# Past attention of the samples by pairs of batches, its pages brought by the sync queue

### What is the reference?

```python
ckv_past = cache_mla_ckv[page_table].reshape(db, -1, KV_LORA)        # 8 x 2048 x 256
krope_past = cache_mla_krope[page_table].reshape(db, -1, ROPE_DIM)   # 8 x 2048 x 64
...
def one_block(blk):                                                  # 16 heads x 4 tokens = 64 rows per batch
    qa, qp, pos = blk
    s = (jnp.einsum('bqhc,bkc->bhqk', qa, ckv).astype(jnp.float32)
         + jnp.einsum('bqhr,bkr->bhqk', qp, kpe).astype(jnp.float32)) * scale
    s = jnp.where(k_pos[None, :] <= pos[:, None], s, -jnp.inf)
    p = jax.nn.softmax(s, axis=-1).astype(ckv.dtype)
    return jnp.einsum('bhqk,bkc->bqhc', p, ckv)
```

### What was edited?

Two batches are worked on together. Their 2 x 64 rows lie in the two halves of the 128 partitions: the products of one batch go to TensorE's columns 0 to 63, those of the other to 64 to 127, alternately. Maximum, exponentials, transposes and sums then work on 128 rows, four times instead of eight. The pool of pages is laid out as two tensors, keys (192 KB a page) and values (128 KB a page). The sync queue brings each page by itself: it loads the page's number from the table in SBUF into a register and issues a DMA with that address, 256 in all. Keys have five slots of four pages, values eight; a key slot is free once its scores are done, a value slot once its values are used. GpSimd no longer takes part. The queries are read in place, and the next weights are loaded after the last pair's keys are used.

```diff
+            def keys(lo, hi):
+                for c in range(lo, hi):
+                    pair_, g, e = c // 8, c % 8 // 2, c % 2
+                    if c >= KSLOTS:
+                        eng.wait_ge(s("keys_used"), (c - KSLOTS) // 2 + 1)
+                    at_ = (2 * pair_ + e) * PAGES + 4 * g
+                    for j in range(4):
+                        page = eng.value_load(pages[0:1, at_ + j:at_ + j + 1], min_val=0, max_val=N_POOL - 1)
+                        eng.dma_start(key_slots[c % KSLOTS][:, j, :], A["pool_keys"][ds(page, 1)].squeeze(0))\
+                            .then_inc(s(f"keys_in{c // 2 % 3}"), 16)
+            def values(pair_):
+                for c in range(8 * pair_, 8 * pair_ + 8):
+                    g, e = c % 8 // 2, c % 2
+                    if pair_ >= 1:
+                        eng.wait_ge(s("values_used"), 4 * (pair_ - 1) + g + 1)
...
+            eng.wait_ge(ring_used, PLAN["end"]["base"] + RING)
+            for pair_ in range(PAIRED):
+                keys(8 * pair_, 8 * pair_ + KSLOTS)
+                if pair_ == 0:
+                    eng.wait_ge(s("mla_out"), 17)
+                values(pair_)
+                keys(8 * pair_ + KSLOTS, 8 * pair_ + 8)
+            eng.wait_ge(s("keys_used"), 4 * PAIRED)
-            eng.wait_ge(s("smla_stored"), NB)
...
-            for G in range(4 * NB):
...
-                for j in range(4):
-                    pg = 4 * G + j
-                    pool.indirect_dma_start(page_slots[G % 6][:, j, :], None, A["pool_rows"],
-                                            bass.IndirectOffsetOnAxis(ap=page_rows[:, pg:pg + 1], axis=0))\
-                        .then_inc(s(f"page_landed{G % 6}"), 16)
...
                 spin(5, 1)
                 for g in range(4):
-                    G = 4 * b + g
-                    page = page_slots[G % 6]
-                    pe.wait_ge(s(f"page_landed{G % 6}"), 64 * (G // 6 + 1))
-                    o = psum[0:64, g, :].rearrange("p (j n) -> p j n", j=4)
+                    n = 4 * p + g
+                    pe.wait_ge(s(f"keys_in{n % 3}"), 128 * (n // 3 + 1))
+                    kv = [key_slots[(2 * n + e) % KSLOTS] for e in range(2)]
                     for c in range(2):
-                        mm(o, q[:, c, :], page[:, :, c * P:(c + 1) * P], start=(c == 0), stop=False)
-                    last = mm(o, q[0:ROPE, 2, :], page[0:ROPE, :, 256:384], start=False, stop=True)
+                        for e in range(2):
+                            mm(psum[64 * e:64 * e + 64, g, :].rearrange("p (j n) -> p j n", j=4), qabs[:, c, 2 * p + e, :],
+                               kv[e][:, :, c * P:(c + 1) * P], start=(c == 0), stop=False, tile_position=(0, 64 * e), skip_group_check=True)
+                    for e in range(2):
+                        last = mm(psum[64 * e:64 * e + 64, g, :].rearrange("p (j n) -> p j n", j=4), qpe[:, 2 * p + e, :],
+                                  kv[e][0:ROPE, :, 256:384], start=False, stop=True, tile_position=(0, 64 * e), skip_group_check=True)
+                    last.then_inc(s("keys_used"), 1)
...
+                    pe.wait_ge(s(f"values_in{g}"), 128 * (p + 1))
                     for j in range(4):
                         pg = 4 * g + j
-                        last = mm(psum[0:64, 7, 0:256], spT[:, pg, :], page_slots[(4 * b + g) % 6][:, j, 384:640], start=(pg == 0), stop=False)
-                    last.then_inc(s("past_used"), 1)
+                        for e in range(2):
+                            last = mm(psum[64 * e:64 * e + 64, 7, 0:256], spT[:, pg, 64 * e:64 * e + 64], value_slots[(8 * p + 2 * g + e) % VSLOTS][:, j, :],
+                                      start=(pg == 0), stop=False, tile_position=(0, 64 * e), skip_group_check=True)
+                    last.then_inc(s("values_used"), 1)
```

More of the change, by code:

```diff
@@ L40 @@
 PAST = PAGES * P
+PAIRED = NB // 2
+KSLOTS, VSLOTS = 5, 8
 MEM = 256
@@ L199, in build @@
         pages = sb("pages", [P, NB * PAGES], I32)
-        page_rows = pages[:, :].bitcast(U32)
         psum = ctx.enter_context(nc.psum_tensor("psum", [P, 8, 512], F32))
@@ L238, in build @@
         memv = region(MEMV, 2, 1024)
-        page_slots = [region(RINGAT + n * 2560, 4, 640) for n in range(4)] + [region(SCR + n * 2560, 4, 640) for n in range(2)]
+        key_slots = [region(RINGAT + n * 1536, 4, 384) for n in range(KSLOTS)]
+        VALUES = RINGAT + KSLOTS * 1536
+        value_slots = [region(VALUES + n * 1024, 4, 256) for n in range(VSLOTS)]
+        SOFT = VALUES + VSLOTS * 1024
+        assert WRING * SLOT <= KSLOTS * 1536 and SOFT + 512 <= SCR + NSCR
         slots = [region(RINGAT + s * SLOT, SLOT) for s in range(RING)]
@@ L279, in build @@
         assert S0 + 1024 + 2048 + 2048 + T <= SCR + NSCR and X0 + 4 * T + 2048 + 512 <= OMLA
[L281 to L288, removed]
+        spT = region(X0, 17, P)
+        os_ = region(X0 + 17 * P, 2, MLA_H * SAMP)
+        ob = region(SOFT, 256)
+        ckvn = region(SOFT + 256, 256)[0:SAMP]
+        assert X0 + 17 * P + 1024 <= X0 + 4 * T + 1024
+        sp = region(PROJ + QA * T, PAST + SAMP)
+        assert PAST + SAMP <= 4 * T
         ones = sb("ones", [P, P])
@@ L434, in _ @@
                     tile("mla", j, i, src, TILE if j % 2 == 0 else 1024)
-            eng.wait_ge(s("smla_stored"), NB)
+            def keys(lo, hi):
[13 more added lines that the diff above has]
+                        eng.wait_ge(s("values_used"), 4 * (pair_ - 1) + g + 1)
+                    at_ = (2 * pair_ + e) * PAGES + 4 * g
+                    for j in range(4):
+                        page = eng.value_load(pages[0:1, at_ + j:at_ + j + 1], min_val=0, max_val=N_POOL - 1)
+                        eng.dma_start(value_slots[c % VSLOTS][:, j, :], A["pool_values"][ds(page, 1)].squeeze(0))\
+                            .then_inc(s(f"values_in{g}"), 16)
+            eng.wait_ge(s("setup_landed"), SETUP)
+            eng.wait_ge(ring_used, PLAN["end"]["base"] + RING)
[6 more added lines that the diff above has]
+            eng.wait_ge(s("keys_used"), 4 * PAIRED)
             def weights(stage, i, src):
@@ L497, in _ @@
                 pool.tensor_tensor(hT[:, k, :], hT[:, k, :], x_scale, ALU.mult).then_inc(s("x_normed"), 1)
-            pool.wait_ge(ring_used, PLAN["end"]["base"] + RING)
-            pool.wait_ge(s("pages_ready"), 1)
-            for G in range(4 * NB):
[L502 to L506, removed]
-                for j in range(4):
-                    pg = 4 * G + j
-                    pool.indirect_dma_start(page_slots[G % 6][:, j, :], None, A["pool_rows"],
-                                            bass.IndirectOffsetOnAxis(ap=page_rows[:, pg:pg + 1], axis=0))\
-                        .then_inc(s(f"page_landed{G % 6}"), 16)
             asked = 0
@@ L851, in _, with turn_out @@
             pe.wait_ge(s("ckvn_stored"), 1)
-            def turn_out(b):
-                pe.wait_ge(s("smla_scaled"), b + 1)
+            def turn_out(p):
+                pe.wait_ge(s("smla_scaled"), p + 1)
                 for c in range(2):
-                    last = nc.tensor.transpose(psum[:, 7, 256 + 64 * c:320 + 64 * c], ob[:, c * P:(c + 1) * P], ident[0:64, 0:64])
+                    last = nc.tensor.transpose(psum[:, 7, 256 + P * c:256 + P * c + P], ob[:, c * P:(c + 1) * P], ident)
@@ L857, in turn_out @@
                 last.then_inc(s("smla_out_turned"), 1)
-            for b in range(NB):
-                q = qs2[b % 2]
-                pe.wait_ge(s("qs_ready"), b + 1)
+            pe.wait_ge(s("qabs_stored"), 48)
+            for p in range(PAIRED):
                 for c in range(2):
-                    mm(psum[0:64, 4, 0:SAMP], q[:, c, :], proj[:, CKV + c, SEQ:T], start=(c == 0), stop=False)
-                mm(psum[0:64, 4, 0:SAMP], q[0:ROPE, 2, :], proj[0:ROPE, KROPE, SEQ:T], start=False, stop=True).then_inc(s("past_scored"), 1)
+                    mm(psum[:, 4, 0:SAMP], qabs[:, c, 2 * p:2 * p + 2, :], proj[:, CKV + c, SEQ:T], start=(c == 0), stop=False)
+                mm(psum[:, 4, 0:SAMP], qpe[:, 2 * p:2 * p + 2, :], proj[0:ROPE, KROPE, SEQ:T], start=False, stop=True).then_inc(s("past_scored"), 1)
@@ L879, in weigh_pages @@
+                    for e in range(2):
+                        last = mm(psum[64 * e:64 * e + 64, g, :].rearrange("p (j n) -> p j n", j=4), qpe[:, 2 * p + e, :],
+                                  kv[e][0:ROPE, :, 256:384], start=False, stop=True, tile_position=(0, 64 * e), skip_group_check=True)
+                    last.then_inc(s("keys_used"), 1)
+                if p >= 1:
+                    turn_out(p - 1)
                 def weigh_pages(g):
-                    pe.wait_ge(s("smla_pT"), 5 * b + g + 1)
@@ L881, in weigh_pages @@
-                    if g == 0 and b >= 1:
-                        pe.wait_ge(s("smla_stored"), b)
+                    pe.wait_ge(s("smla_pT"), 5 * p + g + 1)
+                    if g == 0 and p >= 1:
```

(98 more changed lines are left out.)

### What does the profiler show before the change?

One profiled execution on the slowest core, in us unless ns is written; L12 is line 12 of the kernel. 1 busy time (PEld: TensorE's weight loads), 2 busy tenths in 40 slices (PEclk: granted clock), 3 DMA queues, 4 the chain that ended last, 5 costly groups with the idle time before them and its releaser, 6 DMA issues.

```text
span 4687.6 us, 38157 instructions
## 1 busy us (share of the span) xinstructions
PE 3800.2 (81%) x14058; PEld 2323.9 (50%) x14058; DVE 2809.1 (60%) x3725; ACT 390.3 (8%) x882; POOL 1426.6 (30%) x1249
## 2 busy tenths in 40 slices
PE   9999999999999999999999989999999991000000
PEld 7888756643799675555555446444433330000000
DVE  3233324422000138788777668788965558899998
ACT  1012123321000010000000010000000000000000
POOL 0000100045000003444454436212122226777763
PEclk9999999999899999999999999999999996555555
DMA  4112351046566657999999989999999999999998
GB/s 164 72 66 69 124 207 45 27 140 196 201 242 242 241 190 305 377 391 380 405 421 421 382 336 411 370 398 405 391 406 404 419 419 386 393 410 410 410 411 370
DMA packets 234209, 1413.34 MB, mean 302 GB/s; under 512 B 34704, under 2 KB 35536, under 8 KB 86416
## 3 DMA queue, kind: packets, MB, share of 16 engines
q0 software_dynamic: 138960, 916.70, 48.8%
q1 hardware_dynamic: 81984, 458.79, 25.7%
q10 hardware_dynamic: 13088, 35.50, 2.0%
HBM read 1385.08 MB, written 25.75 MB: 301 GB/s over the span
## 4 chain that ended last, share of the span: by engine, by line
PE 69%; DMA 16%; POOL 5%; issue 5%; DVE 4%; ACT 1%; ACTq 0%; SPq 0%; DVEq 0%; POOLq 0%
PE psum L927 25%; PE psum L584 12%; DMA arena<-in_v,arena 11%; PE psum L1063 8%; DMA arena<-in_u_cols 5%; PE psum L1041 4%; PE psum L1018 4%; DVE psum L1989 3%; POOL arena L539 3%; POOL arena L559 2%; PE psum L992 2%; PE psum L872 1%; PE psum L885 1%; PE psum L964 1%; PE psum L656 1%
## 5 line engine op out<-in xcount | busy, mean ns | idle before, releaser
L927 PE MATMUL psum<-arena 128*128 128x160 f32 (+1 forms) x5120 | 1176.6, 393 | 0.8 <-DVE arena L1686 0.8
L927 PEld LDWEIGHTS psum<-arena 128*128 128x128 f32 x5120 | 836.9, 191 | 340.0 <-DVE arena L1686 0.9
L1989 DVE SCALAR_TENSOR_TENSOR psum<-arena,psum 128x2048 f32<-128x2048 f32 x381 | 897.1, 2355 | 175.3 <-DMA arena<-in_v,arena 166.5
L1063 PE MATMUL psum<-arena 128*128 128x512 f32 x2048 | 915.3, 599 | 30.7 <-DMA arena<-in_u_cols 25.1
L539 POOL DMA_INDIRECT arena<-in_v,arena x544 | 647.7, 1191 | 727.6 <-DVE psum L1989 322.8
L539 POOL DMA_INDIRECT arena<-in_u,arena x288 | 386.6, 1342 | 1380.4 <-DVE arena L1804 619.9
L1063 PEld LDWEIGHTS psum<-arena 128*128 128x128 f32 x2048 | 377.6, 190 | 567.8 <-issue 414.6
L584 PE MATMUL psum<-arena 128*128 128x272 f32 x2432 | 562.0, 392 | 0.9 <-issue 0.9
L584 PEld LDWEIGHTS psum<-arena 128*128 128x128 f32 x2432 | 460.8, 190 | 98.8 <-issue 5.5
L1876 DVE SCALAR_TENSOR_TENSOR arena<-arena,pages 128x2048 f32<-128x2048 f32 x128 | 301.1, 2352 | 70.5 <-DMA arena<-in_v,arena 65.5
L1838 DVE CUSTOM_DVE_ANT_0 arena<-arena 128x2048 f32<-128x2048 f32 x128 | 289.6, 2291 | 60.7 <-DMA arena<-in_u,arena 60.2
(11 more groups left out here) (291 smaller groups left out, 2794.5 us busy)
## 6 DMA issues: line engine op xcount, KB each, us to landing
arena<-in_w_merge SPq DMA_DIRECT2D x160, 1024.0 KB, 5.2
arena<-in_u_cols SPq DMA_DIRECT2D x256, 512.0 KB, 10.4
arena<-in_w_out SPq DMA_DIRECT2D x32, 1024.0 KB, 6.2
arena<-in_w_query SPq DMA_DIRECT2D x32, 1024.0 KB, 5.1
arena<-in_w_proj SPq DMA_DIRECT2D x31, 1024.0 KB, 4.9
products<-arena ACTq DMA_DIRECT2D x32, 512.0 KB, 12.3
arena<-in_v,arena POOLq DMA_INDIRECT x544, 12.1
arena<-in_w_mem_k SPq DMA_DIRECT2D x8, 1024.0 KB, 4.7
```

Of the source, the lines that this page charges most:

```text
L927: last = mm(out, w[:, (off + k) * P:(off + k + 1) * P], src[:, k0 + k, lo:hi], start=(k == 0), stop=(k == n - 1))
L1063: last = mm(psum[:, 4 + DENSE * (b % 2) + t, :], hfT_b[:, k0 + k, t * P:(t + 1) * P], u_tiles[n % 4][:, k, :], start=(k0 + k == 0), stop=( ...
L1989: V.scalar_tensor_tensor(a, four(row), atmp_b[:, t, r:r + 1], a if r else four(x1_b[:, t, :]), ALU.mult, ALU.add).then_inc(s("rows_used"), 1)
```

### What were the times without the change?

| | us |
|---|---|
| time before, median of 3 runs (lowest to highest) | 4688.06 (4686.86 to 4688.97) |
| profiled execution: its own time / its span | 4689.5 / 4687.6 |
| TensorE (PE) busy in the span | 3800.2 (81%) |
| VectorE (DVE) busy | 2809.1 (60%) |
| GpSimd (POOL) busy | 1426.6 (30%) |
| gathers of the pages, 128 DMA issues on GpSimd (L509) | 121.3 |

### Faster or slower?

Slower: a run takes 1.5% more time than it did.

The changed kernel takes 4757.8 us, median of 7 runs (4754.5 to 4763.5), against 4687.5 us before (8 runs): 1.0151 times as long, 95% interval 1.0139 to 1.0162. It is 70 us slower. The profiled execution took 4756.4 us with a span of 4754.6 us, 67.0 us longer than before.

What follows compares the result with a forecast made beforehand. TensorE bounded the old stage; sync-queue page loads were to bound the new: 236 x 0.67 = 158 us plus about 20 gives 178 instead of 213; with 5.4 us, 40 us saved: 4648 us, range 4585 to 4715.

Steps and rivals of the forecast that it cites:

- I take it as long as an issue: 0.67 us per page: Sync queue, attention over the past: unpriced register load taken to equal one issue of 0.33 to 0.34 us, 0.67 together.
- The sum around that step: Attention stage: 236 pages x 0.67 is 158 us, plus about 20 us, gives 178 us in place of 213.
- The tail: End of the attention stage: scoring, softmax and values of the last pair add about 20 us.
- The way to the other side: Register load of 0.7 us or more: 1.04 us per page, stage 265 us, about 4735 us; slower given 0.25.
- The products of two batches overlap: TensorE in the attention stage: if 64-wide column groups overlap, a pair costs little more than a batch; about 106 us back.
- The 4577 us that the prediction gave for TensorE alone: Whole kernel's time if TensorE's work alone set the attention stage's length.
- The wait for the value weights: Before L913, behind the attention: a 5.4 us wait goes, since these loads now follow the last key product.
- The DMA engines: Attention stage's 42 MB need about 140 us at the old gathers' rate; with a costless register load, some 4615 us.

### Why was the prediction wrong?

**The main cause.** The kernel became slower, 4757.8 us for 4687.5, because one queue, the sync engine's, now issues 256 page loads in series (20 of them ahead of the stage), 286 us at 1.10 to 1.12 us each, for a stage that took 213 us before; TensorE waited 159.7 us for keys, where it had waited for none. With constant addresses in place of the ones loaded from the table, and nothing else altered, the changed kernel took 4628.0 us; with constant addresses for the values alone 4674.2 us; with every page still taken from the table, but the values moved to GpSimd's queue, 4646.6 us. The kernel before, altered only so that the sync queue brings its 128 pages by register, took 4686.8 us, as long as before: it is the number of pages on one queue. The prediction said 4648 us, 4585 to 4715 us, faster with a chance of 0.68.

**The step that failed: "I take it as long as an issue: 0.67 us per page".** The prediction multiplied the pages by the cost of one: an issue, and a register load taken to last as long. The issue itself was right, 0.34 us. But the register load was priced as one instruction. The trace shows 268 ns for the load, and behind it 152 ns of register arithmetic, an 18 ns assertion (the bounds given to the load), 42 and 29 ns more to form the address, and about 0.25 us of gaps between six instructions: 0.76 us beside the issue where 0.33 was assumed. The Trainium skill, "Runtime: NRT & Kernel Launch", in the section Instruction fetch mechanics, gives about 200 ns per register for the loads from HBM at launch. No run here shows such a load; the one from SBUF took 268 ns here, only about a third of what a page cost beyond the issue.

**The sum around that step was sound.** It reads: 236 pages after the stage's start, times the cost of a page, and 20 us behind the last page. With 1.10 us it gives 279.6 us for the stage and 66.6 - 5.4 = 61 us of loss, 4749 us; measured, 4757.8. The tail, 20 us in the sum, was 23 us: the last page issued at 1258.1 us, the product behind the stage begun at 1281.2. The way to the other side that the prediction named, a load of 0.7 us or more with 1.04 us per page and 4735 us, is what happened, and it was given too small a chance: a cost that no row priced decided the sign, and the sum broke even at (213 + 5.4 - 20) / 236 = 0.84 us per page.

**The products of two batches overlap: right.** The prediction took it that products of two batches run side by side in TensorE's two column halves. Value products on TensorE's timeline, both at the full clock: first the changed kernel (L911, four pages of each of two batches; 1.00 granted from 1051 to 1066 us), then the kernel before (L885, four pages of one batch; 1.00 granted from 1072 to 1205 us):

```profile
1055.37 1.95 PE L911 MATMUL psum<-arena 128*64 128x256 f32 x16
```

```profile
1090.55 1.94 PE L885 MATMUL psum<-arena 128*64 128x256 f32 x8
```

Sixteen products took 1.95 us; eight took 1.94 before. The Trainium skill, "TensorEngine Tiling (Array Packing)", section Theoretical Speedup, gives up to 2x for a dimension of 64 or less; the trace agrees, with 2.0. TensorE's busy time in the stage fell from 206.6 to 121.8 us, in spite of a lower granted clock. It was worth nothing while the pages set the pace. The 4577 us that the prediction gave for TensorE alone stays untested: TensorE waited for keys in every run by pairs, 33.0 us even with constant addresses.

**The wait for the value weights: right.** The first product behind the stage (L940) waits 0.7 us, for VectorE's last copy of the stage, where 5.4 us of waiting for the weights stood before.

**The DMA engines: right in size.** The prediction allowed 4615 us for a costless register load, with the engines' rate as the limit; with constant addresses it was 4628.0 us. That the engines' rate set this time is not shown: they were used to 77% from 994 to 1165 us, and the sync queue waited 20 us for slots. The changed kernel came nowhere near that limit: its engines were used to 49.8%.

**The lower clock comes with the waiting, and costs little.** From 994 to 1281 us TensorE was granted 0.71 of full speed, against 0.99 in the stage before; it stood idle for keys in 159.7 us of that time. Eight score products of the changed kernel (L894) just behind such a wait, then eight that followed other work:

```profile
1045.43 3.68 PE L894 MATMUL psum<-arena 128*64 128x512 f32 x8 [4.86 <-DMA arena<-in_pool_keys]
...
1066.11 1.94 PE L894 MATMUL psum<-arena 128*64 128x512 f32 x8
```

The granted clock was 0.64 from 1040 to 1049 us, a mean over both levels (1.2 and 2.4 GHz), and 1.00, 2.4 GHz, from 1066 to 1070 us. The scores of the last page took 3.68 us as well, so the clock lengthens the end by about 1.7 us (an estimate, 3.68 - 1.94). Before that it changes nothing: between the stage's first copy and its last page the sync queue never waited for TensorE, so no page came later for it.

**What stays open.** The changed kernel's projections begin 3.6 us later than before (32.0 against 28.4 us), far ahead of the stage. Of this, 2.3 us arise on ScalarE's queue, whose issues of two loads at the start (in_h, in_conv) took 1.80 and 2.42 us instead of 0.51 and 1.01; why they did was not isolated.

### What carries over to other kernels?

Price a DMA with an address from a table as a sequence on one queue, not as an issue and a load: on this chip's sync queue it was six instructions and 1.10 us, so 128 of them did not lengthen a stage of 213 us, while 256 of them, 286 us, set the stage once its TensorE work was down to 121.8 us. Before halving the compute of a stage, work out how long its loads take to issue, by count and not by bytes (a page of 128, 192 or 320 KB cost the queue the same), and move part of them to a queue that is idle. Where one price is unknown, solve the sum for the price at which it breaks even, and let that, not a convenient guess, set the chances.

### What did the runs show of the hardware?

- Taking pages through registers made the sync queue hardly faster than GpSimd's indirect DMA: 1.10 us a page against 0.95 us and a gap of 0.3 us. The Trainium skill, "DMA: Bandwidth & Descriptors", section SWDGE vs HWDGE vs iDMA, calls the sync engine's way the one with "faster setup but less flexible". The issue alone agrees, 0.34 us against 0.95 us, and so does a page at a constant address, 0.47 us; with the register instructions in front of it little of that was left.
- The issue itself took 338 ns in the median with a register address, for pages of 128, 192 and 320 KB alike. With constant addresses, issued back to back, it took 432 ns in the median and up to 1.4 us; the DMA engines were then used to 77% instead of 49%. What held the issues was not isolated.
